# Keeping all squares of the memory rows, and adding them on GpSimd behind the mixer's inputs

**Profiler page.** How to read it: one execution, slowest core, us unless ns; L and a number is a source line. 1 busy time by engine, 2 the same in 40 slices (tenths; PEclk the granted TensorE clock), 3 DMA queues, 4 the chain that set the end, 5 groups by cost and what they waited for, 6 DMA issues and landing times.

```text
span 415.2 us, 8425 instructions
## 1 busy us (share of the span) xinstructions
PE 409.0 (99%) x3372; PEld 383.6 (92%) x3372; DVE 253.1 (61%) x400; ACT 226.7 (55%) x392; POOL 31.9 (8%) x41
## 2 busy tenths in 40 slices
PE   8999999999999999999999999999999999999995
PEld 8999979986879998957899999999999999999995
DVE  5899988576254796453259777766667534454302
ACT  5866957925364484424357666666565443453313
POOL 1004026000000120000022000000000000010010
PEclk9999999999999999999999999999999999999999
DMA  8999858974989968995537545655565555545002
GB/s 277 400 385 365 279 205 233 336 275 172 370 313 339 380 228 321 362 394 234 203 103 250 208 135 193 202 181 167 191 202 201 196 174 193 188 162 182 2 2 104
DMA packets 37257, 96.60 MB, mean 233 GB/s; under 512 B 4186, under 2 KB 13274, under 8 KB 37082
## 3 DMA queue, kind: packets, MB, share of 16 engines
q1 hardware_dynamic: 35106, 92.24, 63.5%
q10 hardware_dynamic: 2112, 3.82, 2.5%
HBM read 91.73 MB, written 4.54 MB: 232 GB/s over the span
## 4 chain that ended last, share of the span: by engine, by line
PE 85%; DVE 7%; DMA 4%; SPq 2%; issue 1%; ACT 1%; DVEq 0%
PE psum L1110 70%; PE psum L832 5%; DVE w_lo L1401 2%; PE psum L1052 2%; DMA raw<-in_w_in 2%; PE psum L960 2%; PE psum L947 2%; DMA pages<-in_page_table 1%; DMA raw<-in_w_ck 1%; SPq L778 1%; DVE mix_lo L1405 1%; PE psum L893 1%; PE psum L931 1%; ACT w_hi L1133 1%; PE psum L953 0%
## 5 line engine op out<-in xcount | busy, mean ns | idle before, releaser
L1401 DVE TENSOR_TENSOR w_lo<-raw,w_hi 128x1024 fp32r<-128x1024 f32 x67 | 82.6, 1243 | 61.0 <-ACT w_hi L1133 60.8
L1133 ACT ACTIVATE w_hi<-raw 128x1024 fp32r<-128x1024 f32 (+1 forms) x73 | 73.8, 1019 | 57.8 <-PE psum L1110 41.6
L1110 PE MATMUL psum<-mix_hi,w_hi 128*128 128x264 f32 (+1 forms) x288 | 82.4, 286 | 0.0
L1110 PE MATMUL psum<-mix_hi,w_lo 128*128 128x264 f32 (+1 forms) x288 | 81.1, 282 | 0.0
L1110 PE MATMUL psum<-mix_lo,w_hi 128*128 128x264 f32 (+1 forms) x288 | 81.1, 281 | 0.0
L1110 PE MATMUL psum<-act_hi,w_hi 128*128 128x264 f32 x232 | 66.5, 287 | 0.5 <-DVE w_lo L1401 0.5
L1110 PE MATMUL psum<-act_lo,w_hi 128*128 128x264 f32 x232 | 65.6, 283 | 0.0
L1110 PE MATMUL psum<-act_hi,w_lo 128*128 128x264 f32 x232 | 65.4, 282 | 0.0
L1110 PEld LDWEIGHTS psum<-mix_hi,w_hi 128*128 128x128 f32 x288 | 54.0, 188 | 1.0 <-issue 0.8
L1110 PEld LDWEIGHTS psum<-mix_lo,w_hi 128*128 128x128 f32 x288 | 54.0, 188 | 0.1
L1110 PEld LDWEIGHTS psum<-mix_hi,w_lo 128*128 128x128 f32 x288 | 54.0, 188 | 0.0
(11 more groups left out here) (208 smaller groups left out, 813.9 us busy)
## 6 DMA issues: line engine op xcount, KB each, us to landing
raw<-in_w_down SPq DMA_DIRECT2D x20, 512.0 KB, 3.3
raw<-in_w_up SPq DMA_DIRECT2D x18, 512.0 KB, 3.8
raw_more<-in_w_up SPq DMA_DIRECT2D x14, 512.0 KB, 3.7
stage<-in_mem_v SPq DMA_DIRECT2D x12, 512.0 KB, 6.6
raw_more<-in_w_down SPq DMA_DIRECT2D x12, 512.0 KB, 4.2
stage<-in_cache_v SPq DMA_DIRECT2D x16, 256.0 KB, 6.5
keysT<-in_cache_k SPq DMA_DIRECT2D x16, 256.0 KB, 5.4
keysT<-in_mem_k SPq DMA_DIRECT2D x8, 512.0 KB, 6.9
```

Of the source, the lines that this page charges most:

```text
L1110: mm = pe.matmul(out, a, b, start=first and m == 0, stop=end_ and m == 2)
L1133: return nc.scalar.activation(out, in_, ACT.Copy, scale=scale)
L1401: V.tensor_tensor(lo_of(c), raw_of(c), hi_of(c).bitcast(F32), ALU.subtract).then_inc(w_lo_ready, 1)
```

**Starting point.**

| | us |
|---|---|
| median of 3 runs | 417.15 (416.82 to 417.28) |
| the profiled execution's own time | 417.26 |
| its span | 415.2 |
| TensorE busy | 409.0 (99%) |
| VectorE busy | 253.1 (61%) |
| ScalarE busy | 226.7 (55%) |
| GpSimd busy | 31.9 (8%) |
| granted TensorE clock | 0.999 |

**Computes.**

```python
def rmsnorm(x, g):
    y = x * lax.rsqrt(jnp.mean(x * x, axis=-1, keepdims=True) + EPS)
    return y * g

def mem_kv(mem, g_mem, w_ck, w_cv):          # mem: 256 rows x 1024
    m = rmsnorm(mem, g_mem)
    return m @ w_ck, m @ w_cv                # 4 heads x 256

h = rmsnorm(x, g_mix)                        # 256 prompt tokens + 8 decode tokens, 1024
u, q, k, v = split(h @ w_in)                 # 512 columns each; q, k with rotary positions
pooled = pool_mix(u)                         # trailing means over 2, 4, 8, 16 rows, minus the row, times w_pool
attn = moba_attend(q, k, v)                  # 8 heads x 64; decode tokens read paged caches
x = x + concat(pooled, attn) @ w_out
x = x + cross_attend(rmsnorm(x, g_cross), mk, mv, w_cq, w_co)   # decode: their own cached memory
x = x + square(relu(rmsnorm(x, g_mlp) @ w_up)) @ w_down         # 4096 wide
y = rmsnorm(x, g_final)
```

**Change tried.** ScalarE writes the eight squares of the memory to a tile of their own, `m_squares`, in place of a ring of three, and no longer waits for the adder. GpSimd adds them only when the four results of `("in", 0)` have left PSUM, and before the sums of the pool windows. The statistic of the memory moves from the jobs of chunk 16 to those of chunk 17, ahead of `m_lo` 7. Room is made by `stage` with seven slots in place of eight, and by `opart` laid over constants (the constants are reordered, and ScalarE waits for the pool differences before it writes there). With seven slots the block `("mV", 1, 0, 3)` follows `("mV", 0, 0, 0)` in its slot, and its load moves from the list of chunk 51 to the head of that of chunk 54. The rest of the diff renumbers semaphore counts.

```diff
-STAGE = 8
+STAGE = 7
...
-    put(16, ("split",), ("stat", "m"), ("exp", 4))
-    put(17, ("m_lo", 7), ("split",))
+    put(16, ("split",), ("exp", 4))
+    put(17, ("stat", "m"), ("m_lo", 7), ("split",))
...
-    51: [("mV", 1, 0, 2), ("mV", 1, 0, 3), ("mK", 1, 2), ("mK", 1, 3)],
+    51: [("mV", 1, 0, 2), ("mK", 1, 2), ("mK", 1, 3)],
...
-    54: [("mV", 0, 1, 1), ("mV", 0, 1, 0), ("mV", 0, 1, 2), ("mV", 0, 1, 3), ("mV", 1, 1, 0), ("mV", 1, 1, 1), ("mV", 1, 1, 2), ("mV", 1, 1, 3)],
+    54: [("mV", 1, 0, 3), ("mV", 0, 1, 1), ("mV", 0, 1, 0), ("mV", 0, 1, 2), ("mV", 0, 1, 3), ("mV", 1, 1, 0), ("mV", 1, 1, 1), ("mV", 1, 1, 2), ("mV", 1, 1, 3)],
...
-        opart = sb("opart", [P, 2, CN], F32, early)
...
+        m_squares = sb("m_squares", [P, KT, MEM], F32, early)
...
+        opart = const[:, CONST_AT["cos"][0]:CONST_AT["cos"][0] + 2 * CN].rearrange("p (b n) -> p b n", b=2)
...
+                    elif i[0] == "m":
+                        pe.wait_ge(m_added, KT - 1)
...
-                    square("m", k, src, MEM)
+                    nc.scalar.activation(m_squares[:, k, :], src, ACT.Square).then_inc(m_squared, 1)
...
+                    act.wait_ge(d_ready, len(WINDOWS))
                     copy(opart[:, OPART[job] % 2, :], B).then_inc(free, 1)
...
-            add_squares("m")
-
             gp.wait_ge(pad_ready, 2)
             for f in range(AT):
                 wait_gemm_out(gp, group["in", 0], f)
+            for k in range(1, KT):
+                gp.wait_ge(m_squared, k + 1)
+                if k > 1:
+                    gp.wait_ge(m_added, k - 1)
+                nc.gpsimd.tensor_tensor(ssq[:, 1, 0:MEM], ssq[:, 1, 0:MEM] if k > 1 else m_squares[:, 0, :], m_squares[:, k, :], ALU.add).then_inc(m_added, 1)
```

More of the change, by code:

```diff
@@ L411, in host_constants @@
     parts = {
[L412 to L415, removed]
+        "ones": np.ones((P, P)), "eps": np.full((P, 1), EPS), "cos": cos, "sin": sin,
+        "causal": causal, "head_q": head_q, "inv_count": inv_count, "inv_window": inv_window,
+        "head_x": head_x, "share": share, "spread": spread,
         "ident": np.eye(P),
@@ L540, in build @@
         x_squared, x_summed = sem("x_squared"), sem("x_summed")
+        m_squared, m_added = sem("m_squared"), sem("m_added")
         rstd_ready, cols_ready = sem("rstd_ready"), sem("cols_ready")
@@ L863, in run @@
                         pe.wait_ge(x_summed, 1)
+                    elif i[0] == "m":
+                        pe.wait_ge(m_added, KT - 1)
                     else:
-                        pe.wait_ge(sq_added, (KT - 1) * m)
+                        pe.wait_ge(sq_added, (KT - 1) * (m - 1))
                     last = pe.matmul(B[:, 0:n], ones, ssq[:, m % 2, 0:n], start=True, stop=True)
@@ L1067, in sum_result @@
                 S, B = (psum[:, banks_of(len(GROUPS) - 1)[x], :] for x in (1, 2))
-                pe.wait_ge(sq_added, (KT - 1) * (m - 1) + KT - 2)
+                pe.wait_ge(sq_added, (KT - 1) * (m - 2) + KT - 2)
                 for t in range(2):
@@ L1072, in sum_result @@
                 turn_result(*Y_PARTS[0])
-                pe.wait_ge(sq_ready, KT * m)
+                pe.wait_ge(sq_ready, KT * (m - 1))
                 for t in range(2):
@@ L1147, in square @@
                 m = NORM[norm]
-                added = (KT - 1) * (m - 1) + max(k - SQ_SLOTS, 0)
+                added = (KT - 1) * (m - 2) + max(k - SQ_SLOTS, 0)
                 if added > 0:
                     act.wait_ge(sq_added, added)
-                if k == 0 and m >= 2:
+                if k == 0:
                     wait_full(act, ("stat", {2: "x", 3: "m", 4: "c"}[m]))
@@ L1690, in add_squares @@
                 m = NORM[norm]
-                n = MEM if norm == "m" else T
                 for k in range(1, KT - 1 if norm == "y" else KT):
-                    gp.wait_ge(sq_ready, KT * (m - 1) + k + 1)
+                    gp.wait_ge(sq_ready, KT * (m - 2) + k + 1)
                     if k > 1:
-                        gp.wait_ge(sq_added, (KT - 1) * (m - 1) + k - 1)
-                    nc.gpsimd.tensor_tensor(ssq[:, m % 2, 0:n], ssq[:, m % 2, 0:n], sq[:, k % SQ_SLOTS, 0:n], ALU.add).then_inc(sq_added, 1)
+                        gp.wait_ge(sq_added, (KT - 1) * (m - 2) + k - 1)
+                    nc.gpsimd.tensor_tensor(ssq[:, m % 2, :], ssq[:, m % 2, :], sq[:, k % SQ_SLOTS, :], ALU.add).then_inc(sq_added, 1)
             nc.gpsimd.memset(std[:, 0:P], 0.0).then_inc(warm_ready, 1)
```

**Effect.** Run time stayed within half a per cent, up by 0.18%.

| | before | after |
|---|---|---|
| median of 20 runs each, us | 416.85 (416.49 to 417.93) | 417.61 (417.39 to 418.80) |
| ratio | | 1.0018 (95% interval 1.0012 to 1.0024) |
| the profiled execution, us | 417.26 | 417.57 |
| its span, us | 415.2 | 415.5 |
| GpSimd busy, us | 31.9 | 30.3 |

The changed kernel is slower by 0.76 us. The profiled execution of before was a long one for that kernel, so the two traces differ by less than the medians: 0.31 us in place of 0.76 us.

The account below looks back on a forecast made before the run. The prediction took TensorE to bound the kernel; minus 0.2 us of likely gain and plus 0.5 us of cost gave 417.5 us, with 8 chances in 10 for 416.7 to 418.9 us.

Parts of the forecast that it names:

- The ceiling on the gain: Work freed on ScalarE and VectorE can give TensorE back 0.7 us at most, 0.17%, with 0.2 us counted as likely.
- The named wait of 0.2 us: TensorE's wait for the pool channels, one of its longest named waits behind the start-up in the kernel before.
- the forecast 67.9 us: Time near which the memory's statistic is issued one slot later, about 3 us later than before.
- The stall at chunk 19: TensorE waits 0 to 0.6 us for the memory's last low half, ready at 71.3 to 72.0 us.
- the forecast 1.3 to 2 us: Lag from the memory's statistic to VectorE's reciprocal, taken shorter because a weight split now lies ahead.
- the old 3.2 us: Lag from statistic to VectorE's reciprocal in the kernel before, which held a weight split.
- the strongest way to a slower time: Reciprocal keeps its 3.2 us lag, low half comes at 73.3 us, stall 1.9 us, time 419.0 us.
- the slack: 1.3 us before the change, between the memory's last low half being ready and chunk 19 needing it.
- GpSimd's later sums stretched VectorE: Forecast as a possible addition to the 0 to 0.6 us stall before chunk 19, without a size.
- the late value block: A 512 KB block asked for near 179.5 us lands at 184.2 us, 0.5 us ahead of its product.
- minus 0.2 and plus 0.5 us: The forecast's sum: 0.2 us likely gain from freed ScalarE and VectorE, against 0.5 us of cost, near 417.5 us.

**Why the prediction held, and what it missed.**

The main cause of the 0.76 us is that GpSimd's seven adds, now begun only when the mixer's inputs have left PSUM at 60.2 us, end at 67.46 us, behind the 67.13 us at which TensorE is ready for the memory's statistic. TensorE stands 0.48 us there and loses 0.57 us in all; two waits on the same path follow, 0.13 us at chunk 19 and 0.23 us in chunk 20. Together they are 0.92 us of TensorE's time between the two decode scores (25.53 us in both traces of the changed kernel, 24.61 us in a second trace of the one before and 24.77 us in the first). Runs split these 0.92 us. With the exponential of one head put back behind the statistic the stretch was 25.28 us; with the adds put back early as well it was 24.61 us, and the kernel took 417.14 us beside 417.17 of before. So the late adds cost 0.67 us there and the exponential's place 0.25 us. The late adds also give about 0.4 us back earlier, so that their net cost is near 0.3 us by the traces (0.20 us by the medians, 417.34 against 417.14 us), about the same as the exponential's.

- **The ceiling on the gain (0.7 us at most, 0.2 us likely) held, but the likely part was too small.** TensorE reached the decode scores after 43.77 to 43.79 us in all four traces with late adds, against 43.81 to 44.54 us, 44.17 us on average, in six with early adds and no late load: 0.4 us. In the first trace of the kernel before the adds from 32 to 40 us stretched VectorE's low halves (3.32 and 1.75 us, against 2.36 and 1.22 us without them), and VectorE came later to a scaling of the softmax that TensorE reads at 53 us: 0.18 us there. The add at 55.00 us, which the prediction didn't count, met two low halves of the memory on VectorE (1.36 us in place of 0.87 us) just ahead of the pool channels, for which TensorE waited at 57.65 us: 0.31 us there, in part from a weight whose high half also began 0.3 us later than in the changed kernel. The named wait of 0.2 us was only part of the loss, for gaps shorter than a matmul's modelled time show as none. The gain is no fixed one: with seven slots alone VectorE was stretched as much, and TensorE needed only 43.81 us. The Trainium skill, page "Perfetto Trace Analysis", section "Identifying the Most-Contended Engine", warns that matmul busy time is no good measure of TensorE's headroom; the 99% here hid them, and the trace agrees.
- **The statistic was taken to start when TensorE is ready for it. That is the step that failed.** The prediction followed what comes out of the statistic and never asked when its input would be there. The statistic was issued near the forecast 67.9 us (at 67.61 us), but only because it waited. Seven adds at 0.88 us or more from one start to the next, from 60.24 us, leave little; the last met a low half on VectorE and took 1.76 us in place of 0.73 us. That this collision alone made the wait is worked out from those rows and was not run by itself.
- **The stall at chunk 19 for the memory's last low half (0 to 0.6 us) was right, and 0.13 us in size, in part by luck.** The reciprocal began 1.2 us behind the statistic, under the forecast 1.3 to 2 us and far under the old 3.2 us, as ScalarE had loaded its square root table at 66.50 us, ahead of the statistic (before, the load ran behind it, 66.14 to 67.42 us); so the strongest way to a slower time, the old lag kept and 419.0 us, didn't come. The reciprocal took 1.75 us, and the low half 0.81 us in place of 0.44 us while GpSimd's sums ran. At its old 0.44 us it would have been ready near 70.9 us, before TensorE needed it. The forecast also took chunk 19 to begin at 71.4 us in the kernel before; it began at 71.26 us, so the slack was 1.2 us and not 1.3 us.
- **The wait in chunk 20 was missed.** TensorE's second bank there is that of the column sums. The exponential table was now loaded again (1.28 us) on ScalarE's way to their square root, which began at 75.89 us. With that exponential moved behind the statistic the square root began at 75.34 us, the 0.23 us were gone and the kernel took 417.34 us, against 417.57 and 417.61. With the statistic one chunk later still the kernel took 418.33 us, and in a long execution of it (420.68 us) the same chain made a wait of 2.2 us.
- **GpSimd's later sums stretched VectorE, and that cost little.** A weight's low half at 71.23 us took 2.08 us, against 1.23 us before, but outside the three waits no start on TensorE between the decode scores moved by it.
- **That seven slots and the late value block cost nothing was right.** The block took 4.2 us where 4.7 us were forecast, its product began without a gap at 185.02 us, and the kernel before with seven slots alone took 416.97 us beside 416.96.
- **The sum, and the luck in it.** Predicted were minus 0.2 and plus 0.5 us, a rise of 0.3 us, added to 417.15 us, the median of three executions. Twenty executions of the kernel before have a median of 416.85 us, so the rise was 0.76 us, over twice the forecast. The 417.5 us came within 0.1 us of 417.61 because the starting point was 0.3 us too high. The stretches give minus 0.4 and plus 0.92 us, a net of 0.52 us; the other 0.2 us between the medians isn't shown. From the two traces of each kernel alone the net is smaller still, 0.2 us, and the changed kernel's two begin chunk 3 another 0.2 us later. The traces with late adds reach chunk 3 some 0.17 us later than the rest (15.00 against 14.83 us on average), but the change has nothing there, and single traces scatter by as much.

What stays open: with the adds early and the exponential left in chunk 16, 16 of 23 executions took 1 us or so more (medians of 418.36 and 418.24 us). In the one of them that has a trace, a weight that ScalarE needs at 53 us landed some 1.3 us late; that the others met the same late load is not shown, nor why that kernel should meet it so often. So putting back the adds alone never gave a faster median, and the 0.67 us rest on the traces and on the pair with the exponential moved.

**What to carry to other kernels.**

When work is moved off a crowded stretch, ask first when its result will now be ready, and add the collisions it meets in the new place: here moving the adds won TensorE 0.4 us early and cost it 0.67 us later. Look also at what a moved job does to the order of functions on ScalarE, for a table load put into a chain that frees a PSUM bank can reach TensorE: 0.25 us here. When the effect looked for is 0.3 us, take the time that the forecast is added to from more than three executions. On an engine shown 99% busy, compare the starts of the same instructions in two traces; the differences stand there, and not in the busy time.

**What the runs showed that was not expected.**

- In the execution of 420.68 us, with the statistic behind chunk 18, TensorE was granted 1.00 up to and through its wait of 2.2 us, then 0.50 of full speed, which came back past 81 us; the wait and the slow clock together cost about 3.8 us more than chunk 20 took in the changed kernel.
- A GpSimd add of 0.73 us that began 0.06 us behind a VectorE subtraction of two SBUF tiles took 1.76 us. Of the six steps between the starts of the seven dependent adds, of 0.73 to 0.75 us of work each, five were 0.88 to 0.89 us and one was 1.04 us.
- One kernel's executions can fall into two groups some 1 us apart (417.0 to 417.4 and 418.0 to 419.1 us). A trace of each group is there: in the slower one a load landed some 1.3 us later, and the granted clock over the span was all but the same (1.000 and 0.998).
